# A gated recurrence's key halves on GpSimd, a delta rule's inverse on 32x32 blocks, a router's norm inside the projection

## The diff under test

Three things are changed. In the recurrence's levels GpSimd computes the exponents and operands of the key half, and DVE those of the query half alone. The delta rule's inverse is taken by four levels on the 32x32 diagonal blocks (tiles of 128x128 for four matrices); then the blocks off the diagonal are built from products of 32 and 64, and the multiplications by `eg` are moved into that block. The table reductions for the masks move into the input projection (`m == 23`). The second norm's squares, their sum, root and reciprocal move into the output projection's block, with the router's loads and tables; scaling and shift move into the router's block, where the logits are summed tile by tile in two banks. `place` is renamed `place_at`.

```diff
                 dve.wait_ge(s_bound.sem, s_bound.count(1))
                 s_bound.on(V.tensor_tensor(e_hg[:, 0:GH], a0_, lb, ALU.subtract))
                 s_bound.on(V.tensor_tensor(e_hg[:, GH:2 * GH], a1_, lb, ALU.subtract))
+            if m == 23:
+                for i in range(6):
+                    u = ident if i == 0 else upper[i - 1]
+                    V.tensor_reduce(near[:, i, :], u.rearrange("p (j c) -> p c j", c=B32), AX.X, ALU.add)
+                for i in range(5):
+                    V.tensor_reduce(near_lower[:, i, :], lower[i].rearrange("p (j c) -> p c j", c=B32), AX.X, ALU.add)
...
+                dve.wait_ge(dve_s.sem, marks["n2"])
+                for b in B:
+                    dve_s.on(V.tensor_tensor(Xc[b], X2[b, :, b], wide(near[:, 1, :], b, 2 * GH), ALU.mult))
+                marks["cut"] = dve_s.value
+                dve.wait_ge(dve_s.sem, marks["cut"])
+                dve_s.on(V.tensor_tensor(Xc, wide(near[:, 0, :], ALL, 2 * GH), Xc, ALU.subtract))
-                dve.wait_ge(act_s.sem, act0 + 2)
-                dve_s.on(V.tensor_tensor(kg, mats(k2), eg, ALU.mult))
-                dve_s.on(V.tensor_tensor(qg, mats(q2), eg, ALU.mult))
...
+                    dve.wait_ge(pe_s.sem, marks["turned"] + q)
+                    for b in B:
+                        dve_s.on(V.tensor_copy(Lc[b, 4 * q:4 * q + 4, :], pair(bank[q])[b, :, b]))
+                    marks["lower", q] = dve_s.value
+                dve.wait_ge(dve_s.sem, dve_s.value)
+                dve.wait_ge(dve_s.sem, dve_s.on(V.tensor_tensor(Tc, Lc, wide(near_lower[:, 0, :], ALL, 2 * GH), ALU.mult)))
+                dve_s.on(V.tensor_tensor(Tc, wide(near[:, 0, :], ALL, 2 * GH), Tc, ALU.subtract))
...
+                for q in range(2):
+                    act.wait_ge(pe_s.sem, marks["turned"] + q)
+                    act.wait_ge(dve_s.sem, marks["lower", q])
+                    act_s.on(S.activation(L2[:, 4 * q:4 * q + 4, :], pair(bank[q]), ACT.Copy))
-        triangular_inverse(L2, X2, Tm2, LM2, WW2, P, 4, 2, range(1, 7))
+            def _(pool):
+                pool_s.on(G.memset(Tm2[0:64, :, 0:64], 0.0))
+                pool.wait_ge(dve_s.sem, marks["cut"])
+                pool.wait_ge(pe_s.sem, marks["turned"] + 1)
+                pool_s.on(G.memset(X2, 0.0))
...
+        todo2 = [(n, g) for n in range(1, 5) for g in range(2)]
+        part_of = lambda g: slice(4 * g, 4 * g + 4)
+        compact = lambda b: b[:, 0:4 * B32].rearrange("p (m c) -> p m c", c=B32)
...
+            def _(dve):
+                def mask(i):
+                    n, g = todo2[i]
+                    if i >= 2:
+                        dve.wait_ge(s_w2.sem, i - 1)
+                    s_lm2.on(V.tensor_tensor(LMc[:, part_of(g), :], Lc[:, part_of(g), :], wide(near_lower[:, n, :], ALL, 4), ALU.mult))
+
+                def update(i):
+                    n, g = todo2[i]
+                    dve.wait_ge(s_xw2.sem, i + 1)
+                    s_x2.on(V.tensor_tensor(Xc[:, part_of(g), :], Xc[:, part_of(g), :], compact(bank[2 + g]), ALU.subtract))
+                    s_x2.on(V.tensor_tensor(Tc[:, part_of(g), :], Tc[:, part_of(g), :], compact(bank[4 + g]), ALU.subtract))
+                for i in range(len(todo2) + 2):
+                    if i < len(todo2):
+                        mask(i)
+                    if i >= 2:
+                        update(i - 2)
+                dve.wait_ge(s_x2.sem, 2 * len(todo2))
+                for b in B:
+                    s_grown.on(V.tensor_copy(X2[b, :, b], Xc[b]))
+                for b in B[0:2]:
+                    s_grown.on(V.tensor_copy(Tm2[b, :, b], Tc[b]))
+                dve.wait_ge(s_far2.sem, s_far2.count(2))
+                s_grown.on(V.tensor_scalar(Tm2[B[1], :, B[0]], strip(bank[1], B32)[B[1]], -1.0, None, ALU.mult))
+                dve_s.on(V.tensor_tensor(kg, mats(k2), eg, ALU.mult))
+                dve_s.on(V.tensor_tensor(qg, mats(q2), eg, ALU.mult))
...
+                def products(to, left, right, g):
+                    for q in range(4):
+                        for b in B:
+                            mm = T.matmul(to[b, q * B32:q * B32 + B32], left[b, 4 * g + q, :], right[b, 4 * g + q, :], start=True, stop=True)
+                    return mm
...
+                for i in range(len(todo2) + 1):
+                    if i < len(todo2):
+                        block_product(i)
+                    if i >= 1:
+                        corrections(i - 1)
+                pe.wait_ge(s_x2.sem, 2 * len(todo2))
+                for m in range(2 * GH):
+                    for lo, hi in ((B[0], B[1]), (B[2], B[3])):
+                        mm = T.matmul(bank[6][lo, m * B32:m * B32 + B32], L2[hi, m, lo], Xc[hi, m, :], start=True, stop=True)
+                s_far2.on(mm)
+                pe.wait_ge(s_far2c.sem, s_far2c.count(2))
+                for m in range(2 * GH):
+                    T.matmul(bank[1][B[1], m * B32:m * B32 + B32], W5[B[0], m, :], Tc[B[0], m, :], start=True, stop=True)
+                    for lo in (B[0], B[2]):
+                        mm = T.matmul(bank[0][lo, m * B32:m * B32 + B32], Tc[lo, m, :], W5[lo, m, :], start=True, stop=True)
+                s_far2.on(mm)
+                pe.wait_ge(s_grown.sem, s_grown.count(7))
+                pe.wait_ge(s_far2c.sem, s_far2c.count(4))
+                low_, high_ = slice(0, 64), slice(64, P)
+                for m in range(2 * GH):
+                    mm = T.matmul(bank[2][low_, m * 64:m * 64 + 64], L2[high_, m, low_], X2[high_, m, high_], start=True, stop=True)
+                s_far2.on(mm)
+                pe.wait_ge(s_far2c.sem, s_far2c.count(5))
+                for m in range(2 * GH):
+                    mm = T.matmul(bank[3][low_, m * 64:m * 64 + 64], Tm2[low_, m, low_], W6[low_, m, :], start=True, stop=True)
+                s_far2.on(mm)
...
+                    s_wc2.on(S.activation(WWc[:, part_of(g), :], compact(bank[g]), ACT.Copy))
+                act.wait_ge(s_far2.sem, s_far2.count(1))
+                for lo in (B[0], B[2]):
+                    s_far2c.on(S.activation(W5[lo], strip(bank[6], B32)[lo], ACT.Copy))
+                act.wait_ge(s_far2.sem, s_far2.count(2))
+                for lo, hi in ((B[0], B[1]), (B[2], B[3])):
+                    s_far2c.on(S.activation(X2[lo, :, hi], strip(bank[0], B32)[lo], ACT.Copy, scale=-1.0))
+                act.wait_ge(s_far2.sem, s_far2.count(3))
+                s_far2c.on(S.activation(W6[0:64], strip(bank[2], 64)[0:64], ACT.Copy))
+                act.wait_ge(s_far2.sem, s_far2.count(4))
+                s_far2c.on(S.activation(X2[0:64, :, 64:P], strip(bank[3], 64)[0:64], ACT.Copy, scale=-1.0))
...
-                    ref = v[:, :, 0, (1 << n) - 1:1 << n].broadcast_to([P, GH * T2 >> (n + 1), 1 << n])
                     if t >= 2:
-                        dve.wait_ge(s_qk.sem, 2 * t + (0 if t > 2 else -2))
-                    s_e.on(V.tensor_tensor(e[:, :, 1, :], v[:, :, 1, :], ref, ALU.subtract))
-                    s_e.on(V.tensor_tensor(e[:, :, 0, :], ref, v[:, :, 0, :], ALU.subtract))
+                        dve.wait_ge(s_qk.sem, t + 1 if t > 2 else 1)
+                        dve.wait_ge(s_low_k.sem, s_low_k.count(t - 1))
...
-                    s_qk.on(V.tensor_tensor(halves(Kb[t % 2], n)[:, :, 0, :], halves(flat(kB), n)[:, :, 0, :], halves(E[t % 2], n)[:, :, 0, :],
                                             ALU.mult))
...
-                    act.wait_ge(s_e.sem, 2 * t + 3 if t else 2)
+                    act.wait_ge(s_e.sem, t + 2 if t else 1)
+                    act.wait_ge(s_low_e.sem, s_low_e.count(t + 1))
                     s_ee.on(S.activation(E[t % 2], E[t % 2], ACT.Exp))
                 decays(0)
                 s_ee.on(S.activation(cross_e[:, 1], bcum[:, :, P:T2], ACT.Exp))
-                act.wait_ge(s_e.sem, 3)
+                act.wait_ge(s_e.sem, 2)
                 s_ee.on(S.activation(cross_e[:, 0], cross_e[:, 0], ACT.Exp))
                 decays(1)
                 decays(2)
...
-                for r in range(1, 5):
-                    pool.wait_ge(s_m.sem, r + 1)
-                    if r >= 2:
-                        pool.wait_ge(s_acc.sem, r - 1)
-                    s_acc.on(G.tensor_tensor(summed, summed, masked, ALU.add))
+                def exponents(t):
+                    n = LEVELS[t]
+                    if t >= 2:
+                        pool.wait_ge(s_low_k.sem, s_low_k.count(t - 1))
+                        pool.wait_ge(s_qk.sem, t + 1 if t > 2 else 1)
+                    s_low_e.on(G.tensor_tensor(halves(E[t % 2], n)[:, :, 0, :], edge_of(n), halves(flat(bcum), n)[:, :, 0, :], ALU.subtract))
+
+                def operands(t):
+                    n = LEVELS[t]
+                    pool.wait_ge(s_ee.sem, t + 3 if t else 1)
+                    if t >= 2:
+                        pool.wait_ge(s_a.sem, t + 1 if t > 2 else 2)
```

(192 more changed lines are left out.)

42 lines of the change are left out of this document (10 added, 32 removed).

## What the kernel has to compute

```python
def second_block(x, c, ...):
    mod = jnp.einsum('bd,de->be', silu(c), w_ada[l]) + b_ada[l]
    sh1, sc1, g1, sh2, sc2, g2 = jnp.split(mod, 6, axis=-1)
    h = rms_norm_2(x, norm1_w[l]) * (1.0 + sc1[:, None]) + sh1[:, None]
    x = x + g1[:, None] * token_mixer(h, ...)
    h = rms_norm_2(x, norm2_w[l]) * (1.0 + sc2[:, None]) + sh2[:, None]
    x = x + g2[:, None] * moe(h, ...)
    return rms_norm_2(x, final_norm_w)

# gated_delta_chunked, one chunk
L = jnp.where(strict, jnp.einsum('bhncd,bhnsd->bhncs', kb, kc) * decay, 0.0)
sol = lax.linalg.triangular_solve(L + jnp.eye(CHUNK), rhs, left_side=True, lower=True, unit_diagonal=True)

# hgrn2_chunked, one chunk, b_n the running sum of logf
decay = jnp.exp(jnp.where(causal, b_n[..., :, None, :] - b_n[..., None, :, :], -jnp.inf))
A = jnp.einsum('bhtd,bhsd,bhtsd->bhts', q_n, k_n, decay)

# moe, the router
scores = jax.nn.sigmoid(xt @ w_router)
```

## Where the time went without the edit

| what | value |
|---|---|
| time, median of 3 runs | 1706.25 us (1704.33 to 1706.89) |
| the profiled execution: its time, its span | 1702.79 us, 1701.1 us |
| TensorE busy | 1504.4 us (88%) |
| DVE busy | 997.1 us (59%) |
| ScalarE busy | 673.6 us (40%) |
| GpSimd busy | 136.7 us (8%) |
| granted TensorE clock, mean | 0.933 |
| inverse, first mask to last update | 746.8 to 798.5 us |
| level stage, first exponents to the modulation's last addition | 836.9 to 873.8 us |
| last evacuation of the output projection | 917.05 us |
| scores' first use by DVE | 939.95 us |

### Its profile

The page is one execution under the profiler, slowest core; times in us unless marked ns, Lnnn a source line. Parts: engine busy times, 40 slices in busy tenths (PEclk is TensorE's granted clock), DMA queues, the critical chain, the costliest instruction groups (busy, mean ns, idle before and its releaser), DMA issues. The chain is left out here.

```text
span 1701.1 us, 29858 instructions
## 1 busy us (share of the span) xinstructions
PE 1504.4 (88%) x12212; PEld 1250.1 (73%) x12212; DVE 997.1 (59%) x1515; ACT 673.6 (40%) x920; POOL 136.7 (8%) x249
## 2 busy tenths in 40 slices
PE   6978697999999989976447889999999999999996
PEld 6976385999999989846337767777777777777773
DVE  5645564576775468733654646666666665656653
ACT  4342333546443445401533324444444444444442
POOL 7000000001000001000100020000000010000000
PEclk9986699999999999969678889999999999999998
DMA  7422300445554746430232558888889889888880
GB/s 253 166 99 75 125 4 2 149 164 183 198 199 152 170 100 150 162 135 0 79 122 81 205 200 337 337 334 334 338 329 331 331 338 336 337 334 334 339 325 25
DMA packets 113224, 349.32 MB, mean 205 GB/s; under 512 B 9633, under 2 KB 33392, under 8 KB 96448
## 3 DMA queue, kind: packets, MB, share of 16 engines
q1 hardware_dynamic: 103184, 315.75, 51.8%
q0 software_dynamic: 8240, 27.40, 5.3%
q10 hardware_dynamic: 1664, 4.26, 0.7%
HBM read 345.15 MB, written 2.23 MB: 204 GB/s over the span
## 5 line engine op out<-in xcount | busy, mean ns | idle before, releaser
L2996 DVE TENSOR_TENSOR weights_lo<-raw_weights,weights_hi 128x2048 fp32r<-128x2048 f32 x99 | 223.8, 2288 | 82.5 <-ACT weights_hi L2900 82.5
L2900 ACT ACTIVATE weights_hi<-raw_weights 128x2048 fp32r<-128x2048 f32 x99 | 185.5, 1910 | 23.5 <-DMA raw_weights<-in_w_gate 19.8
L2702 PE MATMUL bank<-x_hi,weights_hi 128*128 128x256 f32 x544 | 154.8, 285 | 0.0
L2703 PE MATMUL bank<-x_lo,weights_hi 128*128 128x256 f32 x544 | 154.7, 284 | 0.0
L2704 PE MATMUL bank<-x_hi,weights_lo 128*128 128x256 f32 x544 | 154.7, 284 | 0.0
L411 PE MATMUL bank<-in_x_hi,in_w_hi 128*128 128x256 f32 (+2 forms) x456 | 133.3, 292 | 3.7 <-DVE in_w_lo L360 3.7
L411 PE MATMUL bank<-in_x_hi,in_w_lo 128*128 128x256 f32 (+2 forms) x456 | 131.7, 289 | 0.0
L411 PE MATMUL bank<-in_x_lo,in_w_hi 128*128 128x256 f32 (+2 forms) x456 | 131.4, 288 | 0.0
L2782 PE MATMUL bank<-raw_weights,gathered_pair 128*64 128x512 f32 x512 | 113.4, 595 | 0.0
L2702 PEld LDWEIGHTS bank<-x_hi,weights_hi 128*128 128x128 f32 x544 | 105.2, 193 | 2.3 <-issue 1.6
L1534 DVE TENSOR_TENSOR ffn_weights_lo<-weight_ring,ffn_weights_hi 128x2048 fp32r<-128x2048 f32 x33 | 75.6, 2292 | 53.4 <-ACT ffn_weights_hi L1529 53.4
(11 more groups left out here) (607 smaller groups left out, 3737.7 us busy)
## 6 DMA issues: line engine op xcount, KB each, us to landing
raw_weights<-in_w_gate SPq DMA_DIRECT2D x64, 1024.0 KB, 8.9
raw_weights<-in_w_up SPq DMA_DIRECT2D x64, 1024.0 KB, 9.0
raw_weights<-in_w_down SPq DMA_DIRECT2D x64, 1024.0 KB, 7.9
weight_ring<-in_w_in SPq DMA_DIRECT2D x17, 2048.0 KB, 9.2
mixer_memory<-in_w_ada SPq DMA_DIRECT2D x96, 256.0 KB, 3.9
weight_ring<-in_w_ffn_in SPq DMA_DIRECT2D x22, 1024.0 KB, 6.2
weight_ring<-in_w_ffn_out SPq DMA_DIRECT2D x5, 2048.0 KB, 7.7
weight_ring<-in_w_out SPq DMA_DIRECT2D x4, 2048.0 KB, 7.6
```

What stands on the lines that cost most here:

```text
L2702: T.matmul(out_, hi[:, d, cut], x_hi[:, d, :], start=(d == 0), stop=False)
L2703: T.matmul(out_, hi[:, d, cut], x_lo[:, d, :], start=False, stop=False)
L2900: S.activation(w_hi[:, n % 4, :], raw_w[:, k % RAW, :], ACT.Copy).then_inc(s_hi.sem, 1)
L2996: V.tensor_tensor(w_lo[:, n % 4, :], raw_w[:, k % RAW, :], w_hi[:, n % 4, :].bitcast(F32), ALU.subtract).then_inc(s_lo.sem, 1)
```

## Expected

The prediction took one chain of stages, each closed by a meeting of all engines, as the bound. Gains of 25 (inverse) and 8 (router), less 2 (levels) and 1 (clock), gave 30 us, so 1676 us, range 1662 to 1692.

## Measured

The edit saved 1.4% of the run time.

The changed kernel takes 1682.01 us, the median of four runs (1677.02 to 1688.62), against 1706.57 us before (1704.33 to 1707.63): a ratio of 0.986, 95% interval 0.9816 to 0.9904, or 24.6 us less. The profiled execution took 1688.62 us with a span of 1686.9; the one of before had 1702.79 and 1701.1.

A forecast was written before the change was run, and what follows sets the result against it.

The forecast's parts named there:

- Stages in a row add up: Whole program: a chain of stages closed by all-engine meetings, so time cut ahead of the expert loads comes off the end.
- The inverse, 25 us: Delta rule's inverse: eight steps at 2.4 us, 19, plus 7 for joining, some 27 instead of 52 us.
- The levels, a loss of 2: Recurrence's levels: no gain from relieving DVE, which waits behind the modulation's pieces; GpSimd's four adds take 4 us; 2 lost.
- The router, 8 us: Last evacuation to scores' first use, 22.9 us: squares, sums and one meeting leave; reciprocal, scaling, splits stay; about 8 gained.
- A lower clock behind the sparser inverse, 1 us: After the delta rule's inverse: a lower TensorE clock, because the new inverse is sparser, may cost 1 us.

## Afterwards

### Why the prediction was right

The forecast was 1676 us, from 1662 to 1692: 25 us gained in the delta rule's inverse and 8 in the router, 2 lost in the recurrence's levels and 1 by the clock, 30 in all. The time is 1682.01, a gain of 24.6. The main cause of the 24.6 us is the delta rule's inverse: in the trace it shrank from 52.0 to 32.5 us, with that part alone the kernel fell from 1704.77 to 1689.44 us, and with the old inverse put back into the changed kernel it took 1696.41. The router's norm inside the projection is the second cause, 8.3 to 8.5 us in every pair of traces. The term that was mis-sized is the inverse: 25 us forecast, 19.5 measured.

- **Stages in a row add up: right.** 19.5 and 8.5 us less, with 1.1 to 3.1 more in the chain behind the inverse, make 25 to 27, against 24.6 measured. The difference lies within the scatter of runs, and part of it may be the later start of the delta rule in the traces with the new inverse.
- **The inverse, 25 us: right in kind, 5.5 too much.** The forecast took eight steps at 2.4 us, 19 us, and 7 for the joining of the blocks, which it rounded up to 27. The steps took 23.0 and the joining 9.5. The price of a step's 48 products, 1.5 us, was right, with some luck: it was taken from products of 128x32 in a stage with another clock (0.72 before, from 826 to 873 us, against 0.50 in the steps), which the forecast called 32x32. Steps without a stop took 2.2 to 2.5 us, as forecast. What was not in the sum is that small products are many instructions: 1,536 of TensorE's matmuls and weight loads in eight steps, where the old twelve steps had 544. TensorE stopped after every 254 or so, 4.8 us in four stops; without them the steps come to an estimated 18.2. The granted clock, the other candidate, was 0.50 there, but with extra products that raised it to 0.95 the steps still took 23.6 us, and with half of the products, at a clock of 0.50 again, they took 12.6 with a single stop of 0.42. Six instruction packets moved in the steps' 23.0 us, with 1,536 instructions of TensorE, and two in the old inverse's 52.0 us, with its 544. That TensorE waited for them in the stops is the author's reading of these counts and of the times, 2.4 to 2.8 us from a packet to a stop's end; no view names the engine that the packets are for. That the joining took 2.5 us more than its 7 is not taken apart; with the extra products and the clock at 1.00 it took 8.7.
- **The levels, a loss of 2: not seen.** That DVE's relief would gain nothing was right: its masks wait for products that stand behind the modulation's pieces on TensorE, which themselves wait 10.5 us for weights by DMA (8.8 before). GpSimd's operations were priced at 2 us and took 1.34 and 1.61; DVE's own halves stretched from 0.68 to 1.04 and 1.11. Neither shows in the stage, which took 35.7 to 40.0 us with GpSimd's halves and 36.8 to 38.6 without. A loss of 2 would be hidden in that scatter.
- **The router, 8 us: right.** The stretch from the last evacuation to the scores' first use went from 22.9 to 14.4 us. Squares and sum run beside the projection, so that the reciprocal starts 2.2 us behind the last evacuation and not 9.6; reciprocal, scaling and the two splits, 4.5 us together, remain, as the forecast had it.
- **A lower clock behind the sparser inverse, 1 us: right in kind, 1.1 to 3.1 in size.** The chain took 14.5 us at a granted clock of 0.88 behind the old inverse, and 15.6 to 17.6 at 0.63 to 0.77 behind the new one, in five traces. Extra products within the inverse, which raised its clock, left the chain at 17.5 us and 0.63.

### What to carry to other kernels

Where small products replace large ones, count instructions as well as busy time: in this kernel TensorE, in a chain of 32x32 products, stopped after every 254 instructions or so, while instruction packets of 16 KB moved 3.7 to 4.6 us apart, and the four stops took 4.8 of 23.0 us. The sign of it here was a gap that recurred at a fixed count of instructions, wherever in the program that fell; the label "issue" alone was not, for the gaps that are waits for DVE's updates carry it too. And before an engine is relieved, look at what its next wait ends on: here TensorE waited 10.5 us for the modulation's weights by DMA, and the masks 10.1 us for its products, so neither the relief nor the slower engine showed in the stage beyond a scatter of some 4 us.

### What the runs showed of the hardware

- In the eight steps of the changed kernel packets of 16 KB moved on the instruction queue 3.7 to 4.6 us apart, and TensorE stopped four times, for 0.98, 1.11, 0.66 and 2.07 us; each stop ended 2.4 to 2.8 us after a packet had moved. The stops came after 325, 452, 579 and 705 records, and with other instructions put between after 326, 452, 579 and 706.
- DVE and GpSimd on SBUF at once, in the changed kernel's levels: DVE's 128x512 operation of two SBUF inputs took 0.68 us alone (at 836.06 us) and up to 1.75 beside GpSimd (at 841.64), whose own took 1.04 to 1.81. The records overlap and don't show which of the two held the other up, or how.
- With idle time filled by products of the identity the granted clock went from 0.50 to 0.95 in the steps, from the second on, and to 1.00 in the joining, and fell again to 0.63 in the stage right behind.
